# Two unrolled layers turned into a hardware loop on each engine, with the experts' gate moved to the residual

## What was changed

Five engines' Python loops over the two layers become hardware loops, with `L` in a register, so that each wait's count and each slice that depends on `L` is worked out at run time. The eviction of an expert's down projection becomes a copy without the gate, and the residual after the experts is done by `gated_residual`, which the kernel already uses after `w_out`: it multiplies each 128x512 bank by `GR` into `TMP`, drains, and adds `TMP` to `X`. The wait for `gr_out` moves there.

```diff
-            for L in range(NL):
+            with sp.Fori(0, NL) as L:   # likewise pe, dve, act, pool
                 tu = L * SEC_TURNS
...
                 ins.then_inc(sem("st_ready"), 1)
                 settle()
-                dve.wait_ge(sem("gr_out"), L * 2 + 2)
                 dve.wait_ge(sem("picks_mm"), L * 2 + 2)
...
                         else:
                             spent(dve, w + 5, te)
-                        v.tensor_tensor(YS[:, u, :], bank((7, 4)[u]), GR[:, u * 512:(u + 1) * 512], ALU.mult).then_inc(sem("ys_out"), 1)
+                        v.tensor_copy(YS[:, u, :], bank((7, 4)[u])).then_inc(sem("ys_out"), 1)
                 dve.wait_ge(sem("expert_done"), L * NE + NE + 1)
-                for t in range(TT):
-                    v.tensor_tensor(X[:, t, :], PS[:, 2 * t:2 * t + 2, :].rearrange("p b n -> p (b n)"), X[:, t, :], ALU.add).then_inc(
-                        sem(("x_half", "x_ready")[t]), 1)
-                settle()
+                gated_residual(L * 2 + 2, settle, settle, False)
```

More of the change, by code:

```diff
@@ L1120, in _ @@
                 return
-            for L in range(NL):
+            with pe.Fori(0, NL) as L:
                 tu = L * SEC_TURNS
@@ L1902, in gated_residual @@
                 settle()
-            for L in range(NL):
+            with dve.Fori(0, NL) as L:
                 tu = L * SEC_TURNS
@@ L2414, in _ @@
                 return
-            for L in range(NL):
+            with act.Fori(0, NL) as L:
                 tu = L * SEC_TURNS
@@ L2629, in _ @@
                 return
-            for L in range(NL):
+            with pool.Fori(0, NL) as L:
                 norm(L * 2 + 5)
```

## What the kernel has to compute

```python
def second_block(x, c, positions, w_mod, ...):
    for l in range(DEPTH):                       # DEPTH = 2
        mod = (c_act @ w_mod[l] + b_mod[l])[:, None, :]
        sh1, sc1, g1, sh2, sc2, g2 = jnp.split(mod, 6, axis=-1)
        h = rmsnorm_2(x, norm1_g[l]) * (1.0 + sc1) + sh1
        proj = h @ w_in[l]
        cq, ckv, kr, pu, cx, cb, cc, gl = jnp.split(proj, IN_OFFSETS, axis=-1)
        ya = mla_branch(...)                     # attention, 8 heads
        yb = pool_branch(...)
        yc = conv_branch(...)
        merged = gates[:, :, 0] * ya + gates[:, :, 1] * yb + gates[:, :, 2] * yc
        x = x + g1 * (merged @ w_out[l])
        h2 = rmsnorm_2(x, norm2_g[l]) * (1.0 + sc2) + sh2
        x = x + g2 * ec_moe(h2, w_router[l], w_gate[l], w_up[l], w_down[l])
    return rmsnorm_2(x, final_g)

def ec_moe(h, w_router, w_gate, w_up, w_down):   # 16 experts, each takes its 32 best tokens
    aff = jax.nn.softmax(h @ w_router, axis=-1)
    top_val, top_idx = lax.top_k(aff.transpose(0, 2, 1), cap)
    xg = jax.vmap(lambda hb, ib: hb[ib])(h, top_idx)
    y = silu(xg @ w_gate) * (xg @ w_up) @ w_down * top_val
    return zeros.at[top_idx].add(y)
```

## Baseline

| | |
|---|---|
| median of 3 runs | 2478.61 us (2474.32 to 2483.26) |
| profiled execution, its own time | 2478.61 us |
| its span | 2476.5 us |
| mean granted TensorE clock | 0.913 |
| busy: TensorE, VectorE, ScalarE | 81%, 37%, 25% of the span |
| chain that ended last | TensorE 57%, DMA 32%, VectorE 6%, ScalarE 3%, issue 1% |
| bytes read, mean rate | 639.21 MB, 259 GB/s over the span |
| experts' stretch 1390 to 1840 us | TensorE busy 332.49 us, DMA share 0.90, 368 GB/s |
| second layer's stretch 1840 to 2040 us | TensorE busy 186.90 us, DMA share 0.40, 159 GB/s |

### Its profile

One profiled execution on the slowest core, in us unless ns is written; L12 is line 12 of the kernel. 1 busy time (PEld: TensorE's weight loads), 2 busy tenths in 40 slices (PEclk: granted clock), 3 DMA queues, 4 the chain that ended last, 5 costly groups with the idle time before them and its releaser, 6 DMA issues.

```text
span 2476.5 us, 34299 instructions
## 1 busy us (share of the span) xinstructions
PE 2015.2 (81%) x14440; PEld 1358.8 (55%) x14440; DVE 904.4 (37%) x1647; ACT 612.0 (25%) x1034; POOL 32.9 (1%) x50
## 2 busy tenths in 40 slices
PE   7877788998988998999986667666999986666665
PEld 6756556886855786878752222222878652222222
DVE  4644564666545566544330100001544330000001
ACT  3222133441113443455230000000455230000000
POOL 0010000000000000000000000000000000000000
PEclk9988999998999999999988888887999988888887
DMA  8201023674964576442459999999632459999997
GB/s 317 105 1 36 2 103 136 238 268 172 383 229 156 205 274 233 140 149 76 198 235 428 426 426 427 426 426 411 222 137 92 193 215 428 425 427 427 427 426 322
DMA packets 150875, 641.75 MB, mean 259 GB/s; under 512 B 9374, under 2 KB 30904, under 8 KB 117622
## 3 DMA queue, kind: packets, MB, share of 16 engines
q1 hardware_dynamic: 144474, 637.13, 65.0%
q10 hardware_dynamic: 6300, 3.20, 0.4%
HBM read 639.21 MB, written 1.10 MB: 259 GB/s over the span
## 4 chain that ended last, share of the span: by engine, by line
PE 57%; DMA 32%; DVE 6%; ACT 3%; issue 1%; DVEq 1%; POOL 0%; SPq 0%; ACTq 0%
DMA ring<-in_w_down 31%; PE psum L1265 6%; PE psum L889 5%; PE psum L890 5%; PE psum L891 5%; PE psum L1387 4%; PE psum L987 3%; PE psum L661 2%; PE psum L1255 2%; PE psum L868 2%; PE psum L1144 1%; PE psum L1145 1%; PE psum L1143 1%; PE psum L692 1%; PE psum L1004 1%
## 5 line engine op out<-in xcount | busy, mean ns | idle before, releaser
L1367 PE MATMUL psum<-ring,arena 128*32 128x256 f32 x4096 | 294.1, 438 | 182.8 <-DMA ring<-in_w_up 140.0
L1367 PEld LDWEIGHTS psum<-ring,arena 128*32 128x32 f32 x4096 | 142.5, 122 | 337.2 <-issue 149.0
L1387 PE MATMUL psum<-ring,arena 128*32 128x512 f32 x1024 | 164.5, 774 | 89.0 <-DMA ring<-in_w_down 79.3
L889 PE MATMUL psum<-arena_r 128*128 128x512 f32 x512 | 208.1, 406 | 13.9 <-DVE arena_r L1750 7.1
L2120 DVE TENSOR_TENSOR arena<-psum,arena 128x256 f32<-128x256 f32 x32 | 13.6, 425 | 552.1 <-PE psum L1367 552.1
L891 PE MATMUL psum<-ring_r,arena_r 128*128 128x512 f32 x512 | 205.5, 401 | 0.0
L1484 DVE TENSOR_TENSOR ring_r<-ring,arena_r 128x2048 fp32r<-128x2048 f32 x64 | 143.7, 2288 | 85.6 <-ACT arena_r L2181 85.5
L2127 DVE TENSOR_TENSOR arena<-psum,arena 128x512 f32<-128x512 f32 x64 | 44.3, 692 | 265.8 <-PE psum L1387 264.3
L2181 ACT CAST arena_r<-ring 128x2048 fp32r<-128x2048 f32 x64 | 119.5, 1903 | 71.5 <-PE psum L891 71.5
L1387 PEld LDWEIGHTS psum<-ring,arena 128*32 128x32 f32 x1024 | 32.6, 126 | 186.4 <-DMA ring<-in_w_down 97.6
L2560 ACT ACTIVATE arena<-psum 128x256 f32<-128x256 f32 x32 | 12.3, 385 | 494.7 <-PE psum L1367 494.7
(11 more groups left out here) (402 smaller groups left out, 3332.6 us busy)
## 6 DMA issues: line engine op xcount, KB each, us to landing
ring<-in_w_up SPq DMA_DIRECT2D x64, 2048.0 KB, 26.1
ring<-in_w_down SPq DMA_DIRECT2D x64, 2048.0 KB, 26.2
ring<-in_w_gate SPq DMA_DIRECT2D x60, 2048.0 KB, 26.7
ring<-in_mlp_w SPq DMA_DIRECT2D x32, 2048.0 KB, 7.9
ring<-in_w_mod SPq DMA_DIRECT2D x24, 2048.0 KB, 11.1
ring<-in_w_in SPq DMA_DIRECT2D x20, 2048.0 KB, 8.5
ring<-in_gdn_w_in SPq DMA_DIRECT2D x8, 2048.0 KB, 18.1
ring<-in_dswa_w_in SPq DMA_DIRECT2D x9, 1536.0 KB, 14.3
```

Of the source, the lines that this page charges most:

```text
L889: mm(o, xh, wh, start=start, stop=False, skip_group_check=True)
L1367: ins = mm(PS[32 * j:32 * j + 32, 4 + m, 0:T], XGE[:, 4 * u + kk, :], W(v + 2 * m + u, D)[:, kk, j * T:(j + 1) * T], start=u == 0 and kk = ...
L1387: ins = mm(PS[32 * j:32 * j + 32, (7, 4)[half], :], HTE[:, k % 2, 32 * (k // 2):32 * (k // 2) + 32], W(v + 4 + u, D)[:, j, half * 512:(hal ...
```

## Forecast, written ahead of the run

The prediction took the experts as bound by DMA and only the two ends of a layer as mattering: about +5.8 us for the residual and 4 us for the loops, together +10 us, giving 2488 us, range 2481 to 2504.

## Measured

Change in run time: +0.72%.

The changed kernel took 2492.65 us median (2485.14 to 2499.05, 7 runs) beside 2474.32 us of the kernel before (2471.96 to 2483.26, 7 runs). The ratio is 1.0072, 95% interval 1.0054 to 1.0089: 13 to 22 us slower, 17.8 us in the middle (0.0072 x 2474.32).

A forecast was written before the change was run, and what follows sets the result against it.

The forecast's parts named there:

- The evictions lie under the transfers, so cheaper ones buy nothing: In the experts, evictions turned into plain copies lie under about 27.4 us of transfer per expert, so they gain nothing.
- 3.7 us at the end: At the kernel's end the load of the final gain waits for the longer residual, so all 3.7 us count.
- About 2 us of the residual's delay reach TensorE at the layer boundary: At the layer boundary tile 1's scaling comes 3.7 us later; TensorE's 1.8 us of tile 0 transposes leave about 2 us.
- the 5.8 us that the prediction gave the residual: Sum for the longer residual at the layer boundary and the kernel's end: about +5.8 us.
- 4 us for register arithmetic, column copies and jumps together: Estimate for the loops: register arithmetic ahead of waits and nine column copies, plus one jump per engine, 4 us in all.
- nine column copies: Small copies ahead of tile 1's scaling, with register arithmetic added by the loops; counted within the 4 us.
- A fetch of instructions that stalls an engine while the next weights are loaded: After the jump, an instruction fetch stalls an engine during the next weights' transfers: 15 us or more; no separate chance given.
- the far side: The slow extreme: an instruction fetch after the jump stalls an engine, costing 15 us or more; no separate chance given.
- The registers ahead of the waits: Register arithmetic the loops add ahead of waits, counted within the 4 us for all loop costs.

## Review

### Why the prediction was right in its direction and range, and what it sized wrong

The prediction said 2488 us, slower, with 2481 to 2504 as its range; the kernel took 2492.65 us and was slower by 0.72% (0.54 to 0.89%). Its sum was +10 us, and 17.8 us were measured. That 2488 comes within 4.7 us of the time is in part luck: the sum was set on a median of 2478.61 us from three runs, and seven runs of the kernel before give 2474.32 us.

**The main cause.** Two costs at the ends of a layer, which VectorE puts on the path. The first is its jump back to the start of a long loop body: it stands idle for 6.1 us, with nothing to wait for but its own instructions, between the residual of one layer and the first mean square of the next, and TensorE waits for it. In that time the traces show an 8 KB packet on q14, a DMA queue of the kind "instruction", which no kernel without VectorE's jump has there. With the five loops alone the kernel was 6 us slower (ratio 1.0026, 1.0007 to 1.0044) and had the gap. The second is the longer residual: with the gate moved alone, it was 9 us slower (1.0036, 1.0024 to 1.0049) and had no gap. The two add up to 15 us, within the measured 13 to 22, though each is known to some 3 to 5 us only.

**"The evictions lie under the transfers, so cheaper ones buy nothing": right.** The experts of layer 1 took 429.98 us after 430.65 us, with about 27 us of transfer in the chain for each expert. In the experts of layer 0 alone (1286.27 to 1718.88 us before the change) the DMA engines' busy share was 1.01 at 425 GB/s; the 0.90 that the table of before gives for 1390 to 1840 us takes in the start of the second layer. The copies weren't cheaper either: 692 ns each, as the multiplications were.

**"3.7 us at the end": right.** From the last adding matmuls to the load of the final gain the chain went from 6.13 to 9.93 us, +3.8.

**"About 2 us of the residual's delay reach TensorE at the layer boundary": right in mechanism, nearly in size.** With the gate alone the stretch from the last adding matmuls to the next layer's first projection went from 15.25 to 17.72 us, +2.5; TensorE was through with tile 0 and waited 1.06 us for tile 1. By the runs the moved gate cost 9 us and not the 5.8 us that the prediction gave the residual; its trace shows 6.3 us at the two ends, and where the rest lies is open.

**"4 us for register arithmetic, column copies and jumps together": wrong, and the step that failed is how the jump was priced.** VectorE's loop alone makes the stretch from the last adding matmuls to the next layer's first projection 6.7 us longer (23.97 us with it, 17.26 us with VectorE unrolled and all else the same). The jump was read from the experts' loop, whose jump back shows no idle time on VectorE, and that jump doesn't stand for this one. The experts' body is a short run of instructions; the layer's body holds a whole layer of them, and its start is far behind when the loop comes round. One trace shows the difference: 6.11 us before the first instruction of the layer's body at the jump, at most 0.9 us at the start of the experts' body. When the layers' loop is left instead of repeated, the idle time at that place is 0.33 us, and when it is entered 0.31 us, so it isn't the loop's counting. With VectorE alone unrolled again the gap and its cost went (2485.03 us); with VectorE alone looped they came back (2490.99 us, 24.22 us for the stretch). The nine column copies, which the prediction put on the path, were there and small: they and their registers let tile 1's scaling begin at 1736.99 us, 0.97 us after its factor was ready (1735.47 + 0.55).

**"A fetch of instructions that stalls an engine while the next weights are loaded" was named as the far side, and it is what the runs show.** The whole came to 17.8 us, in the far side's "15 us or more", but the stall itself to 6.1 us. In each of four traces with VectorE's jump beside the loads of weights, one packet of 8 KB on the queue q14, of the kind "instruction", starts 3.9 to 4.0 us into the gap (in the changed kernel at 1731.78 us), takes 0.35 us, and VectorE begins 1.8 us after it. ScalarE's gap of 5.1 us after its own jump holds such a packet too, at 1714.20 us. With VectorE alone looped, the packet in ScalarE's place is gone with ScalarE's gap; with VectorE alone unrolled, VectorE's is gone with VectorE's gap; and in the two kernels without loops over the layers no packet of instructions moves between 1310 and 1745 us. With the loads of the next weights held back until the residual was done, VectorE's packet started 1.6 us into the gap, and the gap fell to 3.56 us, in the one trace of that kernel.

Over the whole run the queues of instructions moved 76 packets (q8) and 36 (q14) in the changed kernel, 73 and 28 before; with VectorE alone looped 73 and 32, with VectorE alone unrolled 76 and 32. The pages of the changed kernel and of the one with VectorE's loop alone:

```profile
q8 instruction: 76, 1.25, 0.2%
q14 instruction: 36, 0.29, 0.0%
```

```profile
q8 instruction: 73, 1.20, 0.2%
q14 instruction: 32, 0.26, 0.0%
```

The Trainium skill, "Runtime: NRT & Kernel Launch", section "Instruction fetch mechanics", says that instructions are streamed ahead in order, and that "Branching breaks sequential prefetch": a taken branch to a target outside a small window of instructions waits for a DMA to bring it. The traces agree with that: 6.1 us with a packet in it where the target is a layer away, at most 0.9 us where it is the head of the experts' loop. What fills the 1.6 us ahead of the packet without the loads, and the 1.8 us behind it, stays open.

**The registers ahead of the waits** cost little. Layer 0 up to the end of its experts took 730.83 us after 729.21 us; it took 1.0 to 1.7 us more than before in each of five traces with loops over the layers and all loads in their old place, and 0.3 us less with the gate moved alone. Layer 1 up to its experts took 296.02 and 298.78 us in two traces of the changed kernel, after 296.48 us, so that a cost of up to 3 us could hide there. With four engines still looped and VectorE unrolled, the kernel was at +10 us (5 to 14), beside +9 us (6 to 12) with the gate alone.

**What stays open.** From the start of the second block on, the traces of the changed kernel show 13.3 and, in a second one, 16.1 us (1502.95 - 1486.83) more than the trace of before. Of these 13.3 us, 12.5 lie at the two ends of a layer. The rest of the 17.8 us was not placed; the interval's 4 us to either side would hold it. The trace of the kernel with the gate moved alone lies only 4.0 us above that of before, since its layer 1 took 2.1 us less up to the experts; how much of the 2.5 us at the boundary reaches the end is known from the runs alone.

### What to carry to other kernels

A jump back over a whole layer cost an engine 5 to 6 us here, and a jump back over the experts' short body at most 0.9 us: price a jump by whether its target has to be fetched again, and look for packets of instructions in the trace. No run here varied the length of a body alone, so where between the two the cost sets in isn't shown. Put the jump where the engine waits for another anyway, as ScalarE did here at no cost, and not between two links of the chain, as on VectorE. Work that is moved out of a stage bound by transfers into the serial end of a layer shows up there, though it is less: four multiplications in place of 32 made the end of the kernel 3.8 us and the layer boundary 2.5 us longer.

### What the runs showed of the hardware that was not expected

- VectorE's idle time after the jump back over a layer was 6.06 to 6.15 us in four traces with some 390 GB/s on the DMA queues, 3.56 us in one with them idle up to the jump; ScalarE's was 5.1 us in the changed kernel. Leaving the loop took 0.33 us.
- Each of these gaps holds one 8 KB packet on a queue of instructions; VectorE began 1.7 to 1.8 us after its end. With the loads of weights beside it the packet started 3.9 to 4.0 us into the gap, without them 1.6 us.
- A copy of 128x512 float32 from PSUM took VectorE 692 ns, the same as multiplying it with a tile in SBUF.
